# Expert loop of layer 1: products placed in TensorE's waits, pair transposes behind expert 0, expert 0's down units in other areas, x kept in memory

### What is the reference?

```
def ec_moe(h, w_router, w_gate, w_up, w_down):
    cap = EC_FACTOR * T // N_EXPERTS                       # 2 * 512 // 16 = 64
    aff = softmax(einsum('btd,de->bte', h, w_router))
    gate, idx = top_k(swapaxes(aff, 1, 2), cap)
    xe = h[idx]                                            # 64 rows of 1024 for each expert
    hid = silu(xe @ w_gate[e]) * (xe @ w_up[e])            # w_gate, w_up, w_down: 1024 x 1024 each
    ye = (hid @ w_down[e]) * gate
    return zeros(T, D).at[idx].add(ye)                     # summed over the experts
...
    x = x + mod_l[5] * rmsnorm(ec_moe(h2, ...), g[3])
```

### What was edited?

Of the four placing products of an expert only the first two stay ahead of the up halves, one ahead of each; the third goes in front of the wait for `hidm`, the fourth behind the transposes, ahead of the wait for `hidL`, and VectorE adds them in the new order and makes the one-hot matrix after them. Of the pair transposes the first two stay in expert 0, at the same two places, and six come behind its down products. Expert 0's two down units are loaded into the area of x and into that of the sums `xn`, and expert 1's down units into slots 4 and 5 as soon as those have landed. Therefore x is written to memory after the mixer (four stores) and read back (one load of 2 MB) behind the last weights, and `xn` is set to zero after expert 0's down products.

```
--- before.py
+++ after.py
@@ -282,7 +282,8 @@
         oh = cut(zone, 23296, None, S)
         iota = cut(zone, 28976, None, S)
         idxf, idx1 = cut(zone, 26620, None, NE), cut(zone, 26640, None, 1)
-        HOT_BANKS = ((4, 5), (7, 6))
+        FIRST_DOWN = {4: x_raw[:, 0:4096], 5: zone[:, 12288:16384]}
+        HOT_BANKS = ((4, 5), (0, 1))
         LAST_PS = (2, 3, 0, 1)
 
 
@@ -1015,8 +1016,8 @@
                                    w[:, k % 4, j * W:(j + 1) * W], start=(k == 0), stop=(k == KD - 1))
                     return i
 
-                def out_half(s, gi):
-                    w = slot_ap(s).rearrange("p (k n) -> p k n", k=4)
+                def out_half(s, gi, at_=None):
+                    w = (slot_ap(s) if at_ is None else at_).rearrange("p (k n) -> p k n", k=4)
                     _, _, M, G, _ = SETS[l][gi]
                     W = D // G
                     for k in range(4 * (s % 2), 4 * (s % 2) + 4):
@@ -1052,8 +1053,7 @@
                                 pe.sem_inc(sem("turn"), 1)
                         for half in range(2):
                             if hot and s == 2:
-                                place(e, 2 * half)
-                                place(e, 2 * half + 1)
+                                place(e, half)
                             pe.wait_ge(w_ready(s + half), e * 16 + 16 * (moe_base[l][s + half] + 1))
                             pe.sem_inc(sem("turn"), 1)
                             i = in_half(s + half, 0)
@@ -1063,17 +1063,19 @@
                             i.then_inc(sem("gate_up"), 1)
                             for half in range(2):
                                 in_half(s + half, 1).then_inc(sem("unit_done"), 1)
-                    if not first and not hot:
+                    if hot:
+                        place(e, 2)
+                    elif not first:
                         pe.wait_ge(sem("xp_in"), 16 * len(pairs))
-                        for p in range(len(pairs)):
-                            pair_T(p)
+                        pair_T(0)
                     pe.wait_ge(sem("hid"), l * PER["hid"] + e + 2)
-                    if hot:
-                        pe.wait_ge(sem("oh_add"), 4 * e + 6)
-                        pe.sem_inc(sem("turn"), 1)
                     for b in range(4):
                         i = tr(bank(6)[:, b * P:(b + 1) * P], hidm[:, b:512:4] if near_rows(l) else hidm[:, b * P:(b + 1) * P], ident)
                     i.then_inc(sem("hid_T"), 1)
+                    if hot:
+                        place(e, 3)
+                    elif not first:
+                        pair_T(1)
                     if first:
                         gather_T(e, 1)
                         pe.wait_ge(sem("hid_c"), e + 2)
@@ -1086,7 +1088,7 @@
                     for s in (4, 5):
                         pe.wait_ge(w_ready(s), e * 16 + 16 * (moe_base[l][s] + 1))
                         pe.sem_inc(sem("turn"), 1)
-                        i = out_half(s, 0)
+                        i = out_half(s, 0, None if first or hot else FIRST_DOWN[s])
                         if not first:
                             i.then_inc(sem("unit_done"), 1)
                     if first:
@@ -1096,6 +1098,10 @@
                             out_half(s, 1).then_inc(sem("unit_done"), 1)
                 if not first:
                     expert(0, False)
+                    for p in range(2, len(pairs)):
+                        pair_T(p)
+                    pe.wait_ge(sem("xp_a"), len(pairs) // 2)
+                    pe.wait_ge(sem("xp_d"), len(pairs) // 2)
                 with pe.Fori(0 if first else 1, NE) as e:
                     expert(e, not first)
                 if not first:
@@ -1489,9 +1495,7 @@
                         act.wait_ge(sem("hid_c"), e + 1)
                         A_(gsil[:, 512:768], bank(4)[:, 0:256], ACT.Silu).then_inc(sem("gsil_c"), 1)
                     if turned_in:
-                        for p in range(0, len(pairs), 2):
-                            act.wait_ge(sem("xe_T"), l * PER["xe_T"] + 2 + p)
-                            A_(*pair_copy(p), ACT.Copy).then_inc(sem("xp_a"), 1)
+                        pair_in(0)
                     act.wait_ge(sem("hid_T"), l * PER["hid_T"] + e + 1)
                     A_(hidL.rearrange("p b g m -> p (b g m)"), bank(6), ACT.Copy).then_inc(sem("hidL"), 1)
                     act.wait_ge(sem("iprev"), l * PER["iprev"] + e + 1)
@@ -1503,8 +1507,13 @@
                         i = A_(ytm[:, 512:768], bank(5)[:, 0:256], ACT.Copy, scale=gcur[:, 1:2])
                     i.then_inc(sem("ytm"), 1)
 
+                def pair_in(p):
+                    act.wait_ge(sem("xe_T"), l * PER["xe_T"] + 2 + p)
+                    A_(*pair_copy(p), ACT.Copy).then_inc(sem("xp_a"), 1)
                 if not first:
                     act_expert(0, True)
+                    for p in range(2, len(pairs), 2):
+                        pair_in(p)
                 with act.Fori(0 if first else 1, NE) as e:
                     act_expert(e)
                 if not first:
@@ -2018,9 +2027,6 @@
                                             bank(HOT_BANKS[t % 2][j]), ALU.add)
                     i.then_inc(sem("oh_add"), 1)
                 if not first:
-                    for x in range(2):
-                        dve.wait_ge(sem(f"xn_out{x}"), l * PER["xn_out"] + 8 * nt(l))
-                    V.memset(xn[:, 0:LT, :], 0.0)
                     dve.drain().then_inc(sem("oh"), 1)
                     dve.drain().then_inc(sem("oh_add"), 6)
                     dve.wait_ge(sem("fills_in"), 16 * NT + 16)
@@ -2035,11 +2041,8 @@
                         dve.wait_ge(sem("ytm"), l * PER["ytm"] + e + 1)
                         V.tensor_copy(gcur[:, 0:1], gval[:, 0, col]).then_inc(sem("iprev"), 1)
                         if hot:
-                            for t in range(LT):
-                                placed(e, t)
-                        V.tensor_copy(idx1, idxf[:, col])
-                        dve.drain()
-                        V.tensor_scalar(oh, iota, idx1, None, ALU.is_equal).then_inc(sem("oh"), 1)
+                            placed(e, 0)
+                            placed(e, 1)
                     if first:
                         dve.wait_ge(sem("gate_up"), 2 * e + 2)
                     else:
@@ -2055,12 +2058,15 @@
                         V.tensor_copy(hidC.rearrange("p b g m -> p (b g m)"), bank(7)[:, 0:256]).then_inc(sem("hidC"), 1)
                         dve.wait_ge(sem("xe_T"), l * PER["xe_T"] + e + 2)
                         V.tensor_copy(icur[0:ns, :], gidx[0:ns, bass.ds(e + 2, 1)]).then_inc(sem("icur"), 1)
-                    elif not hot:
-                        for p in range(1, len(pairs), 2):
-                            dve.wait_ge(sem("xe_T"), l * PER["xe_T"] + 2 + p)
-                            V.tensor_copy(*pair_copy(p)).then_inc(sem("xp_d"), 1)
-                        dve.wait_ge(sem("xp_a"), len(pairs) // 2)
+                    else:
+                        if hot:
+                            placed(e, 2)
+                            placed(e, 3)
+                        V.tensor_copy(idx1, idxf[:, col])
                         dve.drain()
+                        V.tensor_scalar(oh, iota, idx1, None, ALU.is_equal).then_inc(sem("oh"), 1)
+                        if not hot:
+                            dve.wait_ge(sem("xp_a"), 1)
                     if ps is not None:
                         modulate(ps)
                 if first:
@@ -2068,6 +2074,13 @@
                         expert(e, bass.ds(e, 1), False, turned_ps)
                 else:
                     expert(0, slice(0, 1), False, rooms[0][:, 0])
+                    for p in range(1, len(pairs), 2):
+                        dve.wait_ge(sem("xe_T"), l * PER["xe_T"] + 2 + p)
+                        V.tensor_copy(*pair_copy(p)).then_inc(sem("xp_d"), 1)
+                    dve.wait_ge(sem("xp_a"), len(pairs) // 2)
+                    dve.wait_ge(sem("unit_done"), l * PER["unit_done"] + 6)
+                    V.memset(xn[:, 0:LT, :], 0.0)
+                    dve.drain()
                     at_e = 0
                     for room, (_, _, n) in zip(rooms, ROOMS):
                         end_e = min(at_e + 2 * n, NE - 1)
@@ -2077,6 +2090,7 @@
                     expert(NE - 1, slice(NE - 1, NE), True, None)
                 if not first:
                     dve.wait_ge(sem("end_act"), end_act(l, "growS1"))
+                    dve.wait_ge(sem("x_back"), (l + 1) * PER["x_back"])
                     for t in range(LT):
                         dve.wait_ge(sem("last_sq"), t + 1)
                         V.tensor_tensor(gained_last[t % 2], PS[LAST_PS[t]][:, :], grow[:, 0, :], ALU.mult)
@@ -2343,17 +2357,35 @@
                 exp_src = [(A["w_gate"], 0), (A["w_gate"], 512), (A["w_up"], 0), (A["w_up"], 512),
                            (A["w_down"], 0), (A["w_down"], 512)]
 
```

(31 more changed lines are left out.)

### What does the profiler show before the change?

One profiled execution on the slowest core, in us unless ns is written; L12 is line 12 of the kernel. 1 busy time (PEld: TensorE's weight loads), 2 busy tenths in 40 slices (PEclk: granted clock), 3 DMA queues, 4 the chain that ended last, 5 costly groups with the idle time before them and its releaser, 6 DMA issues. The chain is left out here.

```text
span 2517.6 us, 36521 instructions
## 1 busy us (share of the span) xinstructions
PE 2352.9 (93%) x15072; PEld 1510.8 (60%) x15072; DVE 666.5 (26%) x1395; ACT 635.3 (25%) x1151; POOL 556.7 (22%) x311
## 2 busy tenths in 40 slices
PE   5999999999999699999999699999999969999988
PEld 3758878888887344444444376877788733333332
DVE  2271073201032310011111425045111442322223
ACT  4362253321234011111011535243222410000001
POOL 2143321334520011111111314432466010000000
PEclk9999999999999799999999799999999989999999
DMA  6271440221332699999999637332324489999996
GB/s 249 97 289 51 133 118 14 75 76 51 109 134 108 249 391 388 388 388 387 395 389 390 226 119 267 100 94 79 98 86 135 191 342 428 428 428 429 428 428 289
DMA packets 161745, 595.71 MB, mean 237 GB/s; under 512 B 16136, under 2 KB 57488, under 8 KB 142608
## 3 DMA queue, kind: packets, MB, share of 16 engines
q1 hardware_dynamic: 147936, 562.49, 58.4%
q0 software_dynamic: 10224, 25.73, 3.7%
q10 hardware_dynamic: 3488, 6.11, 0.8%
HBM read 576.37 MB, written 21.07 MB: 237 GB/s over the span
## 5 line engine op out<-in xcount | busy, mean ns | idle before, releaser
L482 PE MATMUL ps<-hi_r,ring_r 128*128 128x512 f32 (+1 forms) x1792 | 475.9, 354 | 3.9 <-POOL ring_r L2103 3.9
L1014 PE MATMUL ps<-ring_lo,zone 128*32 128x256 f32 (+1 forms) x3072 | 436.0, 492 | 6.5 <-DVE zone L2000 2.5
L482 PEld LDWEIGHTS ps<-hi_r,ring_r 128*128 128x128 f32 x1792 | 317.3, 190 | 51.5 <-POOL ring_r L2103 4.3
L1014 PEld LDWEIGHTS ps<-ring_lo,zone 128*32 128x32 f32 (+1 forms) x3072 | 161.2, 124 | 273.6 <-issue 246.1
L2103 POOL TENSOR_TENSOR ring_r<-ring_lo,ring_r 128x2048 fp32r<-128x2048 f32 (+1 forms) x58 | 239.9, 4141 | 368.4 <-ACT ring_r L1130 335.7
L482 PE MATMUL ps<-lo_r,ring_r 128*128 128x512 f32 (+1 forms) x896 | 316.2, 353 | 0.0
L1024 PE MATMUL ps<-zone 128*64 128x512 f32 (+1 forms) x2048 | 291.0, 495 | 18.6 <-ACT zone L1496 16.3
L476 PE MATMUL ps<-ring_r,hi_r 128*128 128x512 f32 (+1 forms) x736 | 228.0, 392 | 0.2
L1024 PEld LDWEIGHTS ps<-zone 128*64 128x64 f32 (+1 forms) x2048 | 118.5, 125 | 176.2 <-issue 157.0
L482 PEld LDWEIGHTS ps<-lo_r,ring_r 128*128 128x128 f32 x896 | 170.1, 190 | 23.1
L476 PEld LDWEIGHTS ps<-ring_r,hi_r 128*128 128x128 f32 x736 | 135.5, 189 | 28.4 <-issue 2.2
(11 more groups left out here) (343 smaller groups left out, 2706.0 us busy)
## 6 DMA issues: line engine op xcount, KB each, us to landing
zone<-in_w_down SPq DMA_DIRECT2D x64, 2048.0 KB, 17.3
ring_lo<-in_w_gate SPq DMA_DIRECT2D x62, 2048.0 KB, 17.1
zone<-in_w_up SPq DMA_DIRECT2D x32, 2048.0 KB, 19.5
ring_lo<-in_w_up SPq DMA_DIRECT2D x30, 2048.0 KB, 17.0
ring_lo<-in_w_in SPq DMA_DIRECT2D x52, 1024.0 KB, 5.4
ring_lo<-in_ada_w SPq DMA_DIRECT2D x22, 2048.0 KB, 10.0
ring_lo<-in_w_branch SPq DMA_DIRECT2D x24, 512.0 KB, 6.3
zone<-v_dram SPq DMA_DIRECT2D x128, 64.0 KB, 1.9
```

The costliest lines, as they stand in the source:

```text
L482: i = mm(dst[:, t0:t0 + tw], b[:, kk, f * P:(f + 1) * P], a[:, k, t0:t0 + tw], start=start and n == 0, stop=stop and n == 2)
L1014: i = mm(bank(((2, 4), (3, 5))[s // 2][gi])[j * M:(j + 1) * M, 0:W], xeT[:, k, c0:c0 + M], w[:, k % 4, j * W:(j + 1) * W], start=(k == 0), ...
```

### How fast was the old version?

| | |
|---|---|
| time, median of 3 runs | 2519.86 us (2519.08 to 2520.77) |
| the profiled execution, its own time | 2519.41 us |
| its span in the profile | 2517.6 us |
| granted clock of TensorE, mean over the span | 0.972 |
| TensorE busy | 2352.9 us (93%) |
| DMA, moved over the span | 595.71 MB, mean 237 GB/s |
| DMA in the slices of layer 1's experts (slices 33 to 39 of 40) | 428 GB/s, busy 0.9 or more |

### What was predicted before the run?

The prediction took layer 1's expert loop to be bound by weight transfers, ending with the last down unit's landing. Minus 3, minus 4, plus 0.7, plus 1.9, about minus 4.5 us, gave 2,515.2 us, range 2,510 to 2,519.5.

### Faster or slower?

Run time went up by 0.71%.

| | before | after |
|---|---|---|
| time, median | 2520.28 us (2519.08 to 2520.77) | 2537.77 us (2536.43 to 2539.30) |
| ratio | | 1.0071, 95% interval 1.0059 to 1.0083 |
| span of the profiled execution | 2517.6 us | 2536.9 us |
| from the issue of expert 0's first gate unit (layer 1) to the end | 518.6 us | 540.0 us |
| from there to the issue of expert 2's first gate unit | 77.6 us | 103.0 us |

The change costs 17.5 us, 0.7% (medians of four executions each). The two last rows take the expert loop by itself: the work ahead of it, unchanged but for three of the stores of x, ends a few microseconds earlier or later from one execution to the next (the first gate unit is issued at 1,998.96 us in the profile of before and at 1,996.90 in that of after), so the profiles are compared from that issue on. The loss is all there by expert 2: that issue has moved by 25.4 us, the end by 21.4 us.

The account below looks back on a forecast made before the run.

Parts of the forecast that it names:

- the price of the contention: At the start of layer 1's expert loop, the first gather, 6.3 us long, meets down transfers and loses about 1 us.
- the strongest way to a loss: Added transfers hold up the first gathers by 8 us or more; the expert loop ends near 2,523 us; chance of slower 0.11.
- The prefetch, priced at 4 us less 0.7 for the restart: Expert 1's down units issued earlier close DMA's hole at 2,065 to 2,070 us: minus 4, plus 0.7 us.
- The slack at the end, priced at 3 us: After the last down unit lands, TensorE has some 3 us of slack that the faster loop gives up: minus 3 us.
- TensorE's savings mostly miss the path: In layer 1's experts, up to 32 us of waits leave TensorE, which then simply waits for weights, expert after expert.
- writing x to memory and reading it back: Writing x falls mostly into idle DMA time; reading it back comes behind the last weights.
- the 0.9 us forecast: Pair transposes behind expert 0 end in copies that TensorE awaits, about 0.9 us later than before.

### Why was the prediction wrong?

The prediction was 2,515.2 us, some 4.5 less than before (its terms add up to 4.4); measured were 17.5 more.

**The main cause.** Expert 1's two down units, 4 MB now issued at 2,026 to 2,033 us, beside the gathers, starved the eight gathers that fetch the rows of the 15 later experts in pairs. The DMA engines took the packets of the weights' queue and of the gathers' queue one for one (184 and 188 from 2,036 to 2,044 us), 14.4 KB against 3.7 KB on average, so the gathers moved at a fifth of the bandwidth where before they had had all of it. Being late, they then met expert 1's gate and up units too, at the same rate (178 packets and 185 from 2,052 to 2,060 us). The last gather landed at 2,074.6 us, 38.9 us after its issue; before, issued at 2,039.2, it took some 6.4 us. TensorE waited 20.2 us for it, and behind that wait DMA stood still for 26 us with all six slots full. The loop is bound by the weights' transfers, and the time was not made up for: expert 2's first gate unit was issued 25.4 us later than before, and the end came 21.4 us later, both counted from expert 0's first gate unit.

Shown twice: with expert 1's down units held back until the gathers had landed, the kernel took 2523.7 us instead of 2537.8; with the same loads issued at the same time in rows of 4 KB, 2521.1 us. And with the new areas, loads and stores alone (the memory part) the kernel took 2539.9 us, with the new places of the products and transposes alone (the compute part) 2518.3, for 2520.6 of the kernel before beside them.

The Trainium skill, page "DMA: Bandwidth & Descriptors", section "Queues, rings and completion order", says that a DMA engine goes round between the queues that have work for it and changes over only at the end of a packet. The counts above agree, in packets as the profile counts them: 184 and 188 with unequal packets, 455 and 452 with equal ones.

**The step that failed** was the price of the contention: the prediction took the first gather, 6.3 us long, let it lose 1 us, and left out the eight pair gathers behind it, which TensorE also needs in expert 0. The first lost 2.7 us (9.3 for 6.6 us; 7.0 and 8.2 us in the two kernels that held expert 1's down units back). The others are 4.2 MB by themselves (8 times 128 rows of 4 KB), and the engine time that they had used before, 2,030 to 2,045 us, was the time in which the new loads were put. In the kernel before, the share of DMA (the last column but one) had been full there:

```profile
2030.00:2035.00 5.00, 0.00 (x0) 0.00 (x0) 0.00 (x0) 0.00 (x0) 3.78 (x5) 0.50 0.98 310
2035.00:2040.00 5.00, 2.94 (x13) 1.64 (x15) 2.54 (x3) 0.00 (x0) 4.08 (x4) 0.50 1.03 412
```

The prediction did name an event of this kind as the strongest way to a loss, the first gathers held up by 8 us or more, but with a chance of 0.11 for slower and an end near 2,523 us. The last pair gather was held up by over 30.

**The prefetch, priced at 4 us less 0.7 for the restart, was worth nothing.** The prediction credited the early issue with closing the hole in DMA at 2,065 to 2,070 us. But six of the eight pair transposes moved behind expert 0's down products already free the two down slots 8.9 us earlier. In the kernel with the compute part alone, expert 1's down units were issued 61.8 us after the first gate unit, for 70.7 before. The last of them landed 1.2 us before expert 2's first gate unit was issued, and that issue waited for TensorE: there was nothing left for a still earlier issue to bring. The run agrees: with the down units held back until the gathers had landed, and with the table of token numbers, which had then come late, issued ahead of that wait (called from here on the kernel with nothing late), expert 2's first gate unit came after 78.3 us and the loop took 515.1 us; with the compute part alone, 78.0 and 514.9. Two parts of the change were credited with one and the same hole.

**The slack at the end, priced at 3 us, is about 1 us.** The prediction let the path run from the last down unit's landing through half of the down products, 3.6 us. In the chains of the new order it runs from the last up unit: 3.65 us of up products, 1.06, 0.68 and 1.06 for placing and transposes, 7.05 of down products, 13.5 us in all. Both down units land within 8.2 us of it (with the compute part alone, up at 2,484.8 and the last down at 2,493.0). Counted from the first gate unit, the last weights landed 2.5 us earlier there than before (490.7 for 493.2), and TensorE's down products ended 3.7 us earlier (496.1 for 499.9); the difference, 1.2 us, is what the slack gave.

**What held.** That TensorE's savings mostly miss the path: the 32 us of waits for ScalarE and VectorE went, a steady expert needs 26.0 us instead of 27.8, and TensorE then waits for weights at 29.4 us an expert. That writing x to memory and reading it back cost little: with both, in the kernel with nothing late, the loop took 515.1 us, without them 514.9. The transposes behind expert 0 cost less than the 0.9 us forecast: with the compute part alone the next gate issue came 0.4 us later than before.

**TensorE's clock** added to the loss. The granted clock stood at 1.00 (2.4 GHz) from 2,045 to 2,055 us, fell to 0.50 (1.2 GHz) while TensorE waited, and stayed there from 2,060 to 2,080, over the first 5 us of work. From the first pair transpose to expert 2's gate issue it then took 25.3 us (2,074.6 to 2,099.9), and 23.0 us in the kernel with nothing late (2,051.4 to 2,074.4), where the clock was at 1.00.

**What stays open.** The profiles give the compute part 3.7 us of the loop, and the kernel with nothing late 3.5, while the timed ratios are 0.9990 (0.9980 to 1.0001) and 1.0001 (0.9992 to 1.0011). The profiled execution of the latter was the fastest of its ten. Executions of one kernel scatter by more than 5 us here, so whether the 3.5 us are there on the average isn't settled. Nor did any run take the early down units without the new order of TensorE's work and without late gathers, so what they would bring by themselves is not shown.

### What carries over to other kernels?

Before loads are issued earlier into "idle" DMA time, list every transfer of every queue in that stretch with its bytes and its packet size, and who waits for the last of them: a stream of small packets beside one of large packets got its share by packets here, one fifth. Hold the bulk loads back until the gathers have landed, or give them rows no larger. And when two parts of a change aim at the same hole, price them together: what counts is when the next buffer comes free.

### What did the runs show of the hardware?

Two DMA queues that both had work shared the 16 engines packet for packet in both mixes of sizes: 184 packets of 14.4 KB against 188 of 3.7 KB and 178 of 14.7 KB against 185 of 3.6 KB, and 455 against 452 at 3.6 KB each. Cutting the rows of the down loads from 16 KB to 4 KB cost little bandwidth beside the gathers: from 2,036 to 2,044 us the two queues moved 412 GB/s with it (907 packets, 3.29 MB) and 418 without (372 packets, 3.35 MB).
